# Routing of a mixture-of-experts layer rebuilt: norm per token tile, logits with tokens on the partitions, tables by broadcast operations, gate table built behind expert 0

**Profile.** The page is one execution under the profiler, slowest core; times in us unless marked ns, Lnnn a source line. Parts: engine busy times, 40 slices in busy tenths (PEclk is TensorE's granted clock), DMA queues, the critical chain, the costliest instruction groups (busy, mean ns, idle before and its releaser), DMA issues.

```text
span 1792.0 us, 22706 instructions
## 1 busy us (share of the span) xinstructions
PE 1704.0 (95%) x7858; PEld 1370.1 (76%) x7858; DVE 1332.7 (74%) x1085; ACT 1073.4 (60%) x965; POOL 206.2 (12%) x191
## 2 busy tenths in 40 slices
PE   6999999999999679999999999999999999999995
PEld 5767766667887558888888888888888888888884
DVE  5772534335343857998999899899989998998993
ACT  5543225433232247777777777777777768777772
POOL 3300000000000011111111211121111112111110
PEclk9999999999999889999999999999999999999998
DMA  7323121012242549999999999999999999999993
GB/s 255 108 72 117 48 70 48 24 47 91 97 141 74 203 190 321 371 387 388 363 380 385 371 370 393 383 360 381 386 382 363 387 386 370 380 384 381 363 385 116
DMA packets 104871, 480.31 MB, mean 268 GB/s; under 512 B 10336, under 2 KB 10912, under 8 KB 72032
## 3 DMA queue, kind: packets, MB, share of 16 engines
q1 hardware_dynamic: 94864, 450.46, 65.5%
q0 software_dynamic: 8704, 24.73, 6.1%
q10 hardware_dynamic: 1264, 4.59, 0.6%
HBM read 466.57 MB, written 19.86 MB: 271 GB/s over the span
## 4 chain that ended last, share of the span: by engine, by line
PE 90%; DVE 5%; ACT 3%; issue 1%; POOL 0%; DMA 0%; ACTq 0%; SPq 0%; POOLq 0%; DVEq 0%
PE ps L724 39%; PE ps L1203 21%; PE ps L744 20%; PE ps L1252 1%; PE ps L701 1%; PE ps L694 1%; PE ps L1264 1%; PE ps L1275 1%; DVE el L797 1%; PE ps L712 1%; PE ps L707 1%; PE ps L1214 1%; DVE wl L1330 1%; PE ps L682 0%; PE ps L1223 0%
## 5 line engine op out<-in xcount | busy, mean ns | idle before, releaser
L797 DVE TENSOR_TENSOR el<-ring,eh 128x2048 fp32r<-128x2048 f32 x384 | 860.2, 2283 | 114.4 <-ACT eh L538 114.1
L538 ACT ACTIVATE eh<-ring 128x2048 fp32r<-128x2048 f32 x384 | 728.7, 1918 | 184.5 <-PE ps L724 111.5
L724 PE MATMUL ps<-eh,xh 128*128 128x512 f32 x1024 | 279.7, 395 | 6.2 <-DVE xl L861 6.2
L724 PE MATMUL ps<-eh,xl 128*128 128x512 f32 x1024 | 275.4, 391 | 0.0
L724 PE MATMUL ps<-el,xh 128*128 128x512 f32 x1024 | 275.4, 391 | 0.0
L724 PEld LDWEIGHTS ps<-eh,xh 128*128 128x128 f32 x1024 | 191.0, 189 | 52.1 <-DVE xl L861 7.0
L724 PEld LDWEIGHTS ps<-el,xh 128*128 128x128 f32 x1024 | 193.3, 189 | 40.6
L724 PEld LDWEIGHTS ps<-eh,xl 128*128 128x128 f32 x1024 | 193.3, 189 | 40.4
L744 PE MATMUL ps<-eh,ah 128*128 128x512 f32 x512 | 161.2, 396 | 0.0
L1203 PE MATMUL ps<-hh,wh 128*128 128x512 f32 x384 | 160.5, 418 | 0.0
L1330 DVE TENSOR_TENSOR wl<-ring,wh 128x2048 fp32r<-128x2048 f32 x40 | 92.9, 2324 | 89.1 <-ACT wh L1058 89.1
(11 more groups left out here) (272 smaller groups left out, 1850.3 us busy)
## 6 DMA issues: line engine op xcount, KB each, us to landing
ring<-in_w_gate_up_dram SPq DMA_DIRECT2D x256, 1024.0 KB, 9.3
ring<-in_w_down_dram SPq DMA_DIRECT2D x128, 1024.0 KB, 8.8
ring<-in_w_in_dram SPq DMA_DIRECT2D x26, 1024.0 KB, 4.9
ring<-in_w_mem_kv_dram SPq DMA_DIRECT2D x4, 1024.0 KB, 7.2
ring<-in_w_o_dram SPq DMA_DIRECT2D x4, 1024.0 KB, 4.9
xm<-in_x_dram SPq DMA_DIRECT2D x4, 512.0 KB, 10.8
ring<-in_w_br_sb_dram SPq DMA_DIRECT2D x2, 1024.0 KB, 4.9
ring<-in_w_br_conv_dram SPq DMA_DIRECT2D x2, 1024.0 KB, 4.9
```

The lines of the kernel that those rows point to most:

```text
L538: act.activation(eh[:, n % BUFS, :], ring[:, n % SLOTS, :], ACT.Copy).then_inc(w_hi, 1)
L724: mm = pe.matmul(ps[:, n, :], x_[:, k, :], w_[:, k % BUFS, 512 * n:512 * n + 512], start=False, stop=(k == GU - 1 and z_ == 2))
L797: dve.tensor_tensor(el[:, n % BUFS, :], ring[:, n % SLOTS, :], eh[:, n % BUFS, :].bitcast(F32), ALU.subtract).then_inc(w_lo, 1)
```

**Starting point.**

- median of 3 runs: 1787.54 us (1784.27 to 1789.4)
- profiled execution: 1793.72 us, span 1792.0 us
- TensorE matmuls busy: 1704.0 us, 95% of the span
- VectorE busy: 1332.7 us, 74%
- ScalarE busy: 1073.4 us, 60%
- GpSimd busy: 206.2 us, 12%
- HBM traffic: 271 GB/s over the span
- chain that ended last: PE 90%, DVE 5%, ACT 3%, issue 1%
- chain by line: L724 39% (gate/up), L1203 21% (mixer), L744 20% (down)

**Task.**

```python
x = x + merged @ w_o
hf = rms_norm(x, ffn_norm_g).reshape(512, 1024)
# moe_ffn(hf, ...)
logits = hf @ w_router + b_router                # 512 x 32
top_val, top_idx = lax.top_k(logits, 4)
gate = jax.nn.softmax(top_val, axis=-1)
# every expert e, on the tokens that chose it:
gu = xb @ w_gate_up[e] + b_gate_up[e]
g, lin = jnp.split(gu, 2, axis=-1)
g = jnp.minimum(g, 7.0); lin = jnp.clip(lin, -7.0, 7.0)
y = (g * jax.nn.sigmoid(1.702 * g) * (lin + 1.0)) @ w_down[e] + b_down[e]
x = x + sum over the 4 choices of gate * y
```

**Patch.**

- The norm of `hf` is done per tile of 128 tokens instead of per pair, and the transposes of `hf` are moved into the list of the mixer's steps (the first one sits before the last unit of `o1`). ScalarE takes the logarithm directly from the sum of squares.
- Logits have tokens on the partitions, so that the copy and the transpose back are gone; the router bias is added on VectorE.
- One-hot rows, masks, positions and `slot_is` are each made by one broadcast operation for a pair of tiles (eight choices). `row_at` has 32 columns instead of 192, and columns for further blocks are only made in the fallback.
- VectorE's low parts of expert 0's first three tiles come after the token table instead of between the logits. ScalarE starts its own high parts after the transposes, and issues the stores of `acc_scratch` later.
- The gate table (`gate_at`, products and `gslot`) is made while expert 0 is being multiplied, and is waited for only by expert 0's output and by its down products.
- Expert 0's tiles use the ring's slots in another order, so that the loads of expert 1 wait for the tiles 2 to 7 of expert 0. Expert 0's first two tiles go to the slots that are freed at the end of the mixer and are loaded after tiles 2 to 5.

The diff, with long stretches of removed lines (they can be read in the kernel above), the fallback and declarations left out:

```diff
                 c = part[-1][2]
-                steps += {0: [("square", 0)], 1: [("square", 1)], 2: [("root", 0), ("square", 2)],
-                          3: [("scale", 0), ("square", 3), ("root", 1), ("scale", 1)]}[c]
+                steps += {0: [("square", 0)], 1: [("square", 1), ("scale", 0)], 2: [("square", 2), ("scale", 1), ("hfturn", 0)],
+                          3: [("square", 3), ("scale", 2), ("hfturn", 1), ("hfturn", 2), ("scale", 3), ("hfturn", 3)]}[c]
...
+        posx = rcols(704, 256, E)
+        junk = rcols(1100, 128)
...
+        gate_at = sb("gate_at", [P, NT * TOPK, E], F32, 152)
+        row_at = sb("row_at", [P, NT * TOPK, E], F32, 138)
+        emptyf, dumpf_at = rcols(1000, E)[0:BLK], rcols(1040, E)[0:BLK]
...
+        def slot_of(e, n):
+
+            return (n + SLOTS_MIX) % SLOTS if isinstance(e, int) and e == 0 else n % SLOTS
...
                     if n >= SLOTS:
                         sp_.wait_ge(w_lo, at(0, n - SLOTS) + 1)
-                    elif n < SLOTS_MIX:
-                        sp_.wait_ge(w_lo, NM - SLOTS_MIX + n + 1)
+                    elif slot_of(0, n) < SLOTS_MIX:
+                        sp_.wait_ge(w_lo, NM - SLOTS_MIX + slot_of(0, n) + 1)
                     else:
                         sp_.wait_ge(saved_dve, SAVED_DVE["o1", NT - 1])
                 elif n >= SLOTS:
                     sp_.wait_ge(w_lo, at(e, n - SLOTS) + 1)
                 elif isinstance(e, int) and e == 1:
-                    sp_.wait_ge(w_lo, at(0, n + SLOTS if n + SLOTS < GU else n) + 1)
+                    sp_.wait_ge(w_lo, at(0, n + GU - SLOTS) + 1)
...
-                    for n in range(GU):
+                    for n in (*range(GU - SLOTS, SLOTS), *range(GU - SLOTS)):
                         load(0, n)
-                        if n == SLOTS_MIX:
-                            sp_.wait_ge(parts_out, 32)
-                            load_gu_bias(0, bgu_in)
+                    sp_.wait_ge(parts_out, 32)
+                    load_gu_bias(0, bgu_in)
+                    for n in range(SLOTS, GU):
+                        load(0, n)
                     return
...
-            def save_logits(t):
...
+                act.activation(eh[:, n % BUFS, :], ring[:, slot_of(e, n), :], ACT.Copy).then_inc(w_hi, 1)
+
+            for n in range(2):
+                hi_split(0, n)
+            act.wait_ge(best_ready, 2)
             for t in range(NT):
                 i_ = act.activation(gw[:, t, :], v8[:, t, 0:TOPK], ACT.Exp, bias=gneg[:, t:t + 1], accum_out=gsum[:, t:t + 1])
             i_.then_inc(gexp_done, 1)
+            for n in range(2, EARLY):
+                hi_split(0, n)
+            for t in range(NT):
+                act.dma_start(acc_d[t * P:(t + 1) * P, :], x2[:, t, :]).then_inc(acc_in, 16)
             act.dma_start(acc_d[SEQ:SEQ + BLK, :], x2[0:BLK, 0, :]).then_inc(acc_in, 16)
...
             def save_y(e, used):
+                if isinstance(e, int) and e == 0:
+                    act.wait_ge(gslot_ready, 1)
...
         def routing_pe(pe):
-            def turn_hf(t):
...
             pe.wait_ge(wr_in, 16)
-            for t in range(NT):
+
+            def logits(t):
                 pe.wait_ge(hfT_act, t + 1)
                 for k in range(KD):
-                    pe.matmul(ps[0:E, LOGIT + t, 0:P], wr[:, k, :], hfT[:, k, t * P:(t + 1) * P], start=(k == 0), stop=False)
...
+                    mm = pe.matmul(ps[:, LOGIT + t // 2 * 2, t % 2 * E:(t % 2 + 1) * E], hfT[:, k, t * P:(t + 1) * P], wr[:, k, :],
+                                   start=(k == 0), stop=(k == KD - 1))
+                mm.then_inc(logit_done, 1)
+
+            def positions(h):
+                pe.wait_ge(msk_ready, h + 1)
+                for t in (2 * h, 2 * h + 1):
+                    for u in range(t + 1):
+                        mm = pe.matmul(ps[:, LOGIT + 2 * h + 1, t % 2 * E:(t % 2 + 1) * E], (before if u == t else onesb)[:, :], mskb[:, u, :],
+                                       start=(u == 0), stop=(u == t))
+                mm.then_inc(pos_done, 1)
+
+            def slots(h):
+                pe.wait_ge(choice_ready, h + 1)
+                for x_ in range(h * 2 * TOPK, (h + 1) * 2 * TOPK):
+                    mm = pe.matmul(ps[0:BLK, LOGIT, 2 * E:3 * E], slot_is[:, x_, :], row_at[:, x_, :],
+                                   start=(x_ == 0), stop=(x_ == NT * TOPK - 1))
+                mm.then_inc(slots_done, 1)
+
+            for t in range(NT - 1):
+                logits(t)
+            positions(0)
+            logits(NT - 1)
+            slots(0)
+            positions(1)
+            slots(1)
             for u in range(NT):
-                mm = pe.matmul(ps[:, ROUTE, NT * E:(NT + 1) * E], onesb[:, :], mskb[:, u, :], start=(u == 0), stop=(u == NT - 1))
+                mm = pe.matmul(ps[:, LOGIT + 1, 2 * E:3 * E], onesb[:, :], mskb[:, u, :], start=(u == 0), stop=(u == NT - 1))
             mm.then_inc(pos_done, 1)
 
-
...
+            def gate_slots():
+                pe.wait_ge(gate_ready, 1)
+                for x_ in range(NT * TOPK):
+                    mm = pe.matmul(ps[0:BLK, 4, 0:E], slot_is[:, x_, :], gate_at[:, x_, :], start=(x_ == 0), stop=(x_ == NT * TOPK - 1))
+                mm.then_inc(gslot_summed, 1)
 
             def turn_x(e):
...
             pe.wait_ge(most_ready, 1)
             turn_x(0)
-            pe.wait_ge(gslot_ready, 1)
             pe.wait_ge(pads, 3)
...
                 turn_x(e + 1)
+                if isinstance(e, int) and e == 0:
+                    gate_slots()
...
         def routing_dve(dve, link):
             def lo_split(e, n):
                 dve.wait_ge(w_hi, at(e, n) + 1)
-                dve.tensor_tensor(el[:, n % BUFS, :], ring[:, n % SLOTS, :], eh[:, n % BUFS, :].bitcast(F32), ALU.subtract).then_inc(w_lo, 1)
...
+                dve.tensor_tensor(el[:, n % BUFS, :], ring[:, slot_of(e, n), :], eh[:, n % BUFS, :].bitcast(F32), ALU.subtract).then_inc(w_lo, 1)
+
+            dve.wait_ge(logit_done, 1)
+            for h in range(2):
+                two, eight = slice(2 * h, 2 * h + 2), slice(h * 2 * TOPK, (h + 1) * 2 * TOPK)
+                hot, where = oneh[:, eight, :], posx
+                dve.wait_ge(logit_done, 2 * h + 2)
+                link(dve.tensor_tensor(lg[:, two, :], ps[:, LOGIT + 2 * h, 0:2 * E].rearrange("p (t e) -> p t e", e=E),
+                                       bro.unsqueeze(1).broadcast_to([P, 2, E]), ALU.add))
+                for t in (2 * h, 2 * h + 1):
+                    i_ = dve.max(v8[:, t, :], lg[:, t, :])
+                link(i_)
+                dve.tensor_scalar(gneg[:, two], v8[:, two, 0], -1.0, None, ALU.mult).then_inc(best_ready, 1)
+                for t in (2 * h, 2 * h + 1):
+                    i_ = dve.max_index(i8[:, t, :], v8[:, t, :], lg[:, t, :])
+                link(i_)
+                link(dve.tensor_copy(idx[:, eight].rearrange("p (t k) -> p t k", k=TOPK), i8[:, two, 0:TOPK]))
+                link(dve.tensor_tensor(hot, iotaf[:, 0:E].unsqueeze(1).broadcast_to([P, 2 * TOPK, E]),
+                                       idx[:, eight].unsqueeze(2).broadcast_to([P, 2 * TOPK, E]), ALU.is_equal))
+                with nc.allow_low_precision("sums of at most one"):
+                    dve.tensor_reduce(mskb[:, two, :], hot.rearrange("p (t k) e -> p t e k", k=TOPK), AX.X, ALU.add).then_inc(msk_ready, 1)
+                dve.tensor_tensor(row_at[:, eight, :], hot, rowf[:, eight].unsqueeze(2).broadcast_to([P, 2 * TOPK, E]), ALU.mult)
+                dve.wait_ge(pos_done, h + 1)
+                link(dve.tensor_tensor(where.rearrange("p (t k) e -> p t k e", k=TOPK), hot.rearrange("p (t k) e -> p t k e", k=TOPK),
+                                       ps[:, LOGIT + 2 * h + 1, 0:2 * E].rearrange("p (t e) -> p t e", e=E).unsqueeze(2).broadcast_to([P, 2, TOPK, E]), ALU.mult))
+                link(dve.tensor_reduce(pk[:, eight], where, AX.X, ALU.add))
+                dve.tensor_tensor(slot_is[:, eight, :], iotaf[:, 0:BLK].unsqueeze(1).broadcast_to([P, 2 * TOPK, BLK]),
+                                  pk[:, eight].unsqueeze(2).broadcast_to([P, 2 * TOPK, BLK]), ALU.is_equal).then_inc(choice_ready, 1)
+
+            dve.wait_ge(slots_done, 2)
+            found = ps[0:BLK, LOGIT, 2 * E:3 * E]
+            dve.tensor_scalar(dumpf_at, found, 0.5, dumpf[0:BLK], ALU.is_lt, ALU.mult)
+            link(dve.tensor_scalar(emptyf, found, 0.5, float(NEVER), ALU.is_lt, ALU.mult))
+            dve.scalar_tensor_tensor(tok[:, 0:E], found, -1.0, emptyf, ALU.add, ALU.add).then_inc(tok_ready, 1)
+            dve.scalar_tensor_tensor(row[:, 0:E], found, -1.0, dumpf_at, ALU.add, ALU.add)
+            dve.wait_ge(pos_done, 3)
+            link(dve.tensor_reduce(junk[:, 0:1], ps[:, LOGIT + 1, 2 * E:3 * E], AX.X, ALU.max))
+            dve.memset(tok[:, E:E + 1], NEVER)
             dve.tensor_copy(most[:, 0:1], junk[:, 0:1]).then_inc(most_ready, 1)
-            dve.wait_ge(gexp_done, 1)
...
```

(115 more changed lines are left out.)

136 lines of the change are left out of this document (28 added, 108 removed).

**Outcome.** The kernel now needs 0.73% less time.

The change made the kernel faster, by about half of what was forecast: 1775.74 us median (1774.29 to 1776.28, 4 runs) against 1788.47 us (1784.27 to 1790.6, 4 runs), ratio 0.9927 with a 95% interval of 0.991 to 0.9944, so 12.7 us by the medians. The profiled execution has a span of 1773.8 us against 1792.0 us. Of these 18.2 us, 2.5 us had come about when the mixer's last product ended, at 578.44 us (with one transpose of 1.09 us already in it) against 580.99 us. That is no effect that can be told from scatter: in kernels that are equal up to there this moment lay between 578.35 and 582.34 us.

What follows compares the result with a forecast made beforehand. Outside the routing TensorE sets the end, so the gain is expert 1's earlier start: steps from the mixer's end at 582.1 us reach expert 0 at 612 and expert 1 at 643, 26 us earlier, giving 1762 us, range 1755 to 1769.

Steps and rivals of the forecast that it cites:

- The sign: Whole kernel: chances of 0.95 faster, 0.03 same, 0.02 slower.
- the tables: Routing: second table product of 7.13 us and most of the first, 8.22 us, leave the path to expert 0.
- the ring's order: Expert 0: with the new slots expert 1's loads stream instead of waiting behind tile 7's split; the stretch took 34.5 us before.
- the gather: Ahead of expert 0: given no time of its own; three low parts and x's low part fill 603.5 to 612 us.
- norm and transposes of the last tile: After the mixer's end at 582.1 us: done at 588 us, 5.9 us.
- logits of four tiles: Routing: four tiles at 1.94 us or less, with a wait for the first mask, to 597 us.
- vector chain of the second pair: After the logits: 4.5 us on VectorE, to 601 us.
- table product and token table: After the vector chain: product 2 us, token table at 603.5 us.
- token table to expert 0: Three low parts and the low part of x, from 603.5 to 612 us, 8.5 us.
- expert 0 to expert 1: 96 products in 25 us, then last split and activation 4.6 + 2 us; expert 1 starts at 643 us.
- The low parts: Expert 0's three low parts of 2.29 us leave the logits for behind the token table, still ahead of expert 0.
- The way to the other side: Later experts: loads, gathers and stores collide, 1.2 us for each of 31, about 1795 us; chance of slower 0.02.

**Why the prediction was wrong.**

The forecast was 1762 us, 26 us less than before, with a range of 1755 to 1769; measured were 1775.74 us, 12.7 us less. The sign was right, and so were the tables and the ring's order as sources of the gain. Two terms of the sum were too small: the logits (9 us forecast, 13.6 measured), which were priced at the full clock and ran at half of it, and the way from the token table to expert 0 (8.5 us forecast, 12.75 measured), where the gather was taken to be hidden and was what expert 0 waited for.

For what follows: the mixer is the stage ahead of the routing. The token table says which token sits in which slot of which expert; it is a product of one-hot tables. Each weight tile of 1 MB is split into a high part by ScalarE and a low part by VectorE, and a tile's slot in the ring is free for the next load when its low part is done. The gather fetches the tokens of expert 0.

**The main cause of the gain** is the way the token table is made: by a few broadcast operations for eight choices at once, multiplied with 32 columns instead of 192. With the tables made one choice at a time and 192 wide again, and all else as changed, the kernel took 1782.55 us, so that 6.8 of the 12.7 us went; its token table came 36.6 us after the mixer's last product, against 28.9 us in the changed kernel and 38.7 us before. The second part is the order in which the tiles of expert 0 use the ring's slots, 3.0 us by the medians (1778.71 us with the old order) and 4.3 us in the trace. The third is the gate table that was moved behind expert 0, 1.5 us by the medians (1777.21 us with it put back ahead of expert 0) and 2.4 us in the trace. These medians add up to 11.3 us, but they may be too high: the kernel before took 1.3 to 2.3 us longer beside these runs (1789.77 us, and 1790.79 us beside the wide tables) than beside the changed kernel (1788.47 us). Held against it, the three are worth 4.5, 1.7 and 0.2 us; the tables stay the largest, and what the gate table is worth alone can't be told from nothing by the times. The norm per tile and the new form of the logits were put back in no run, so what they give stays open.

How the terms came out, from the mixer's last product on, in us:

| step | forecast | measured |
|---|---|---|
| norm and transposes of the last tile | 5.9 | 6.7 |
| logits of four tiles | 9 | 13.6 |
| vector chain of the second pair | 4 | 5.2 |
| table product and token table | 2.5 | 3.4 |
| token table to expert 0 | 8.5 | 12.75 |
| expert 0 to expert 1 | 31 | 30.2 |
| sum | 60.9 | 71.8 |

Two sums of the forecast were rounded down by some 0.5 us each: the vector chain was priced at 4.5 us and counted with 4, and 25, 4.6 and 2 us were counted as 31. And 1.2 us for each of 31 experts on top of 1762 us would have been 1799 us, not 1795.

**The logits: 4.6 us more than forecast.** The forecast took 1.94 us a tile from the kernel before, "or less". There the granted clock was 1.00. In the changed kernel it fell to 0.50 (1.2 GHz) at 583 us, 4.7 us after the mixer's last product, and the first 48 of the 64 passes of the logits took 10.08 us. In four of the six variants the clock fell later, at 588 to 592 us; in three of these the chain shows the same 48 passes, with 6.5 to 6.6 us, and the last 16 took 3.45 us in the changed kernel and in these, since they ran at 0.50. So the clock is worth 3.5 us in the logits, from one profile to the next; with the last transposes (1.97 against 1.09 us) the token table came 28.9 us after the mixer's end where the clock fell early, and 24.5 us where it fell late. The half clock goes with the time of the table product, too (2.78 us at 0.50; 1.55 us in a kernel with extra products on TensorE, at 1.00).

That the clock fell because TensorE idles at the mixer's end was a guess of mine, and it doesn't stand as the explanation. With that idle time filled with products the clock went down at 592 us all the same, while the logits ran without a gap, and the kernel took 1775.2 us. And with the same idle time in it, and the same work on TensorE up to 583 us, the clock was at 0.50 in one profile (24 products from 583 to 588 us) and at 1.00 in another (45 products). What in the new logits lets it fall, where the old ones kept it at 1.00 in their one profile until 602 us, stays open. The old ones load 32 columns of weights and stream 128 tokens in each pass, the new ones load 128 and stream 32; no run here put the old form back alone. The page "TensorE: Matmul & The Clock Gate" of the Trainium skill (section "What's actually happening") says that activity releases the throttle, and that the monitor behind it runs freely and doesn't start with the kernel. By that, its moment should vary from run to run, and the traces agree: it fell between 4.5 and 10 us after the mixer's end. The first half these traces don't bear out: the clock fell while TensorE was busy without a gap.

**The gather: 4.2 us more than forecast.** The forecast let expert 0 wait for VectorE's three low parts, with the gather beside them. The low parts ended at 614.3 us; the gather, issued at 608.49, landed at 616.42, and with the transpose (1.53 us at half clock) and the two parts of x expert 0 began at 620.09. Before, this gather was not on the chain: it was issued at 620.82 and landed 4.1 us later, while the products of the gate table ran until 628.63. What had been freed from behind the gate table thus went to the transfer that had been hidden. It is slow for two reasons, and both come from the low parts having been moved behind the token table.

First, each low part releases a 1 MB load that runs beside the gather: with these loads held back until the gather had landed, it took 5.39 us, and expert 0 began 10.2 us after the token table instead of 12.75. Second, its issue on GpSimd took 2.39 us while VectorE was splitting weights, with the loads and without them, and 1.08 us where it was not. With the low parts back between the logits the gather met neither the 1 MB loads nor the splits, only stores of `acc_scratch` (DMA share 1.02 from 608 to 611 us); it took 4.37 us, and expert 0 began 9.2 us after the token table. With the gate table back ahead of expert 0 the low parts came after the gather, and it took 5.0 us with an issue of 1.08 us. The page "SBUF — State Buffer" of the Trainium skill (section "SBUF: two separate sides") says that VectorE and GpSimd share a pair of ports, locked for a whole instruction by the one that starts first, also when VectorE has two inputs in SBUF and GpSimd reads SBUF. By that, an issue that comes during a low part has to wait for its end, since that subtraction reads `ring` and `eh` in SBUF and the issue reads its indices `now` there. The traces agree: the first low part ran from 607.63 to 609.91 us, and the issue, begun at 608.49, was over at 610.88, 1.0 us after it.

**The low parts: counted as a gain, worth nothing on balance.** The forecast listed 3 x 2.29 us as taken from the path to the token table, and had them in its sum again ahead of expert 0. With them put back between the logits the kernel took 1774.85 us. What they cost ahead of the token table depends on the clock. Where it fell early VectorE idles behind the new logits for 8.8 us and later 1.6 us anyway, and the table came after 28.9 us; that the low parts would fit in there is an estimate, as no profile has both. Where it fell late, the table came 24.5 us after the mixer's end with the low parts behind it and 29.2 us with them ahead of it, and expert 0's start after the table gained 3.5 us of that back.

**What held.** From expert 0 to expert 1 the forecast said 31 us and the trace shows 30.2, because expert 1's loads no longer wait behind tile 7: with the old order of the slots it was 34.5 again. Its parts held, too: the 96 products were over after 23.9 us (forecast: 25), and from the last split ahead of the activation to expert 1 it took 6.9 us (forecast: 6.6). The way to the other side, later experts that wait for weights, did not come about: from expert 1 to the end the two profiles differ by 0.3 us.

**The remaining 2.8 us**, from the 10.9 us in the table to the 13.7 us by which the forecast missed, are no term of the kernel. The forecast read its gain from a profiled execution of 1793.72 us and took it off a median of 1787.54 us, 6.2 us less; against that, the mixer's last product ended 3.7 us earlier than the forecast's 582.1. The last 0.3 us are the stretch behind expert 1 and rounding.

**What to carry to other kernels.**

When several things wait at the same point, look up when each would have been ready if the slowest were gone: here a transfer of 4 to 8 us lay hidden behind 7 us of products, and became the chain as soon as these were moved. Work that is moved off one wait should not be moved beside a gather that it slows. A duration taken from a row holds at the clock of that row: for a stretch of small products give the half clock as one of the cases (the same 48 passes took 10.08 or 6.6 us here), and compare two profiles of a stage only where the clock fell at the same point of it.

**What was unexpected of the hardware.**

- TensorE at 5.00 of 5.00 us busy did not keep the clock: during the logits' passes (128x128 weights, 32 columns) it fell from 1.00 to 0.50 in the middle of an unbroken stretch (at about 588, 591, 591 and 592 us in four profiles). One such pass took 0.22 us at 0.50 (3.45 us for 16) and 0.107 us at 1.00 (45 in 4.8 us).
- The clock fell at different moments after the same work: two kernels that are equal on TensorE up to 583 us had it at 0.50 and at 1.00 in the five microseconds behind.
- The issue of one gather on GpSimd took 1.08 to 1.09 us while VectorE had short operations or none, and 2.39 us with VectorE's 128x2048 subtractions beside it, in all five profiles that had them there; it was over 0.9 to 1.0 us after the first subtraction ended.
- A gather beside stores of `acc_scratch` took 4.37 us with the DMA engines fully busy (share 1.02), against 4.1 and 5.0 us with little or nothing beside it and 7.6 to 8.5 us with 1 MB loads and the slow issue.
